# Remainders written over the raw weights, tokens four tiles and input weights two tiles a DMA

## The chip, the cores and the metric

The kernel runs on all eight cores of one Trainium2 chip. Each core has its own TensorE (PE; its weight loads are listed apart, as PEld), VectorE (DVE), ScalarE (ACT), GpSimd (POOL) and SyncE (SP), and sixteen DMA engines. Cores 0 to 3 form one die, cores 4 to 7 the other. The cores do not talk to each other. The time is that of the slowest core in device microseconds.

## The reference, cut to what matters

One encoder layer on 256 tokens of 4096 features: a windowed attention with grouped heads and a SiLU gate, then a per-layer embedding added through a sigmoid gate. `SEQ` is 256, `D_MODEL` 4096, 32 query heads on 8 key heads, all in float32.

```python
h = rms_norm(x, norm_g)
u = h @ w_in                              # 4096 x (2 * 4096 + 2 * 1024)
q, k, v, z = split(u)
q, k = rms_norm(q, q_g), rms_norm(k, k_g)
s = q @ k.T * scale - slopes * distance   # |t - s| <= 128, a sink logit per head
o = softmax(concat(s, sink))[..., :-1] @ v
x = x + (o * silu(z)) @ w_out             # 4096 x 4096
gate = sigmoid(rms_norm(x, ple_norm_g) @ ple_w_gate)   # 4096 x 4096
x = x + (p @ ple_w_proj) * gate
```

## The kernel before

**Division.** A core owns 64 of the 256 tokens (four groups) and half of the output features (two halves). It computes keys and values for all 256 tokens, queries and gates for its own 64. It therefore reads all of `w_in` and half of `w_out`, `ple_w_gate` and `ple_w_proj`, each once, as a stream.

**Precision.** TensorE multiplies in a rounded format. Every float32 weight tile is therefore split: ScalarE copies it rounded into `w_hi` (function `hi`, L420), VectorE subtracts and writes the remainder into `w_lo` (`lo`, L587), and TensorE multiplies the activations' top part by both and their remainder by `w_hi` (functions `both`, L770 and L771, and `keys_values`, L780 to L782). Tokens are split the same way, scaled with the norm's gains `g1` (L424 on ScalarE, L591 and L593 on VectorE).

**Units.** The stream is a list of 456 units (`make_units`). The input weights go in four phases of 32 rows `kt` (128 features each): a row has a unit `a` of 1024 columns (keys, values, a part of the queries; 8 matmuls) and a unit `b` of 1536 columns (the rest of the queries, gates; 6 matmuls), in the order a0, b0, a1, b1 and so on. Then come 128 units of `w_out` and 76 of `w_gate` and `w_proj`, mostly of 1024 columns. Every engine walks the units in this order; work of the attention is threaded in between by unit number. In phase 0 a token tile (128 features x 256 tokens) is loaded, split and squared ahead of each row.

**Rings.** The raw weights land in `raw_w`, a ring of 11,264 columns; `w_hi` and `w_lo` are rings of 5,120 columns. The function `ring` lays the units out ahead of time and says for each after how many finished units its place is free (`RAW_AFTER`, `W_AFTER`). SP issues the loads in order and waits for a place until VectorE has made the remainder of what stood there; ScalarE waits for a place in `w_hi` until TensorE is through with the unit (`unit_done`):

```python
if RAW_AFTER[u] > 0:
    sp.wait_ge(lo_done, RAW_AFTER[u])
sp.dma_start(raw(u), source(unit)).then_inc(raw_in[u % RAW_SEMS], 16)
```

Token tiles land in a ring of eight slots in `S` and `kvs`, which the attention uses later; SP waits before a slot is loaded again for VectorE, and for GpSimd's square (L350, L352) and its copy of the own tokens to `xo` (L348). `xo` is later added to the output sums by matmuls against an identity (`add_x`, L793). The gains `g1` come by a DMA of ScalarE (L528).

Of the kernel before, what the change touches and what calls it, by code (L numbers as in the profile page):

```python
# [53 lines left out]
RAW_COLS, W_COLS = 11264, 5120  # L54
X_RING = 8
# [66 lines left out]
def ring(cols):  # L122

    at, after, held, start = [], [], [], 0
    for u, unit in enumerate(UNITS):
        if start + unit.cols > cols:
            start = 0
        end = start + unit.cols
        under = [v for v in held if at[v] < end and start < at[v] + UNITS[v].cols]
        at.append(start)  # L130
        after.append(max([v + 1 for v in under] + after[-1:], default=0))
        held = [v for v in held if v not in under] + [u]
        start = end
    return at, after


RAW_AT, RAW_AFTER = ring(RAW_COLS)
W_AT, W_AFTER = ring(W_COLS)
RAW_SEMS = max(u - after for u, after in enumerate(RAW_AFTER)) + 1
# [6 lines left out]
def encoder_layer(nc, xT, w_a, w_b, w_out, w_gate, w_proj, pT, g1T, g2T, q_gT, k_gT, sink, key_pos, own_pos, out):  # L146
    ctx = ExitStack()
    with ctx:
# [18 lines left out]
        raw_w = sb("raw_w", [P, RAW_COLS])  # L167
        w_hi, w_lo = sb("w_hi", [P, W_COLS], F32R), sb("w_lo", [P, W_COLS], F32R)
# [28 lines left out]

        def x_st(kt):

            slot = kt % X_RING  # L200
            return S[:, slot, :] if slot < 4 else kvs[:, (slot - 4) // 2, (slot % 2) * SEQ:(slot % 2 + 1) * SEQ]
# [3 lines left out]
        g1, g2 = sb("g1", [P, KT]), sb("g2", [P, KT])  # L205
        qg, kg = sb("qg", [P, 1]), sb("kg", [P, 1])
# [88 lines left out]
        def _(sp):  # L295
            def source(unit):
                if unit.kind == "a":
                    return w_a[unit.part, unit.kt]
                if unit.kind == "b":
                    return w_b[unit.part, unit.kt]  # L300
# [15 lines left out]
            for u, unit in enumerate(UNITS):  # L316
                if unit.kind == "a" and unit.part == 0:
                    kt = unit.kt
                    if kt >= X_RING:

                        sp.wait_ge(x_lo, kt - X_RING + 1)
                        sp.wait_ge(x_squared, kt - X_RING + 1)
                        sp.wait_ge(x_kept, kt - X_RING + 1)
                    sp.dma_start(x_st(kt), xT[kt]).then_inc(x_in[kt % X_RING], 16)
                if RAW_AFTER[u] > 0:
                    sp.wait_ge(lo_done, RAW_AFTER[u])
                sp.dma_start(raw(u), source(unit)).then_inc(raw_in[u % RAW_SEMS], 16)
                if u == FIRST["gate", 1] + STORE_AFTER:
# [8 lines left out]
        def _(pool):  # L337
# [7 lines left out]
            for kt in range(KT):  # L345
                pool.wait_ge(x_in[kt % X_RING], 16 * (kt // X_RING + 1))
# [68 lines left out]
        def _(act):  # L415
            def hi(u):
                act.wait_ge(raw_in[u % RAW_SEMS], 16 * (u // RAW_SEMS + 1))
# [4 lines left out]
            def token_hi(kt):  # L422
                act.wait_ge(x_in[kt % X_RING], 16 * (kt // X_RING + 1))
# [104 lines left out]
            act.dma_start(g1[:, :], g1T).then_inc(g1_in, 16)  # L528
            act.wait_ge(g1_in, 16)
# [54 lines left out]
        def _(dve):  # L584
# [140 lines left out]
            dve.wait_ge(g1_in, 16)  # L725
# [41 lines left out]
        def _(pe):  # L767
# [19 lines left out]
            def add_x(part, sub):  # L787
# [132 lines left out]

            for u, unit in enumerate(UNITS):
# [89 lines left out]
```

## Time and profile before

| what | value |
|---|---|
| median of 3 runs | 850.88 us (849.53 to 851.86) |
| the profiled execution | 858.62 us |
| its span on the slowest core (7) | 856.8 us |
| spans of the eight cores | 849.7 to 856.8 us |
| busy share PE, DVE, ACT, POOL | 85%, 84%, 71%, 29% |
| DMA | 276.07 MB, mean 322 GB/s |

The profile is of one execution, on the slowest core unless another is named. Busy times of the matrix engine overlap, since matmuls are pipelined. A share of DMA is the mean busy share of the sixteen engines; it tells that they have work, not how fast they get on. PEclk is the granted share of TensorE's clock.

### The profile page before, as it was taken

Reading aid. Unit: us, or ns where it says so; the run is one execution under the profiler, and the core shown is the slowest. Engines: PE = TensorE matmul, PEld = TensorE weight load, DVE = VectorE, ACT = ScalarE, POOL = GpSimd, SP = SyncE. Lnnn points to the kernel's source line nnn. Section 1 sums busy time; section 2 is a strip of 40 time slices with the busy share of each in tenths; the row PEclk is TensorE's granted clock in tenths of the full one; section 3 lists DMA queues with packets and bytes.
Section 4 is the critical chain, followed back from the end, with each engine's and each line's share of the span. In section 5 each row is a group of like instructions: output and inputs, shape, how many; then the busy total and the mean of one; then the engine's idle time right before and its main releaser. Section 6 shows DMA issues by size and latency. Waiting matters only on the chain.

```text
span 856.8 us, 8530 instructions; the slowest of 8 cores (849.7 to 856.8 us)
## 1 busy us (share of the span) xinstructions
PE 728.9 (85%) x2886; PEld 521.1 (61%) x2886; DVE 715.5 (84%) x686; ACT 610.8 (71%) x693; POOL 246.8 (29%) x189
## 2 busy tenths in 40 slices
PE   4877887899999899999899999887787787777687
PEld 3555555688777688777687777565464454444354
DVE  5989999978888878887978878979778788888786
ACT  4666667776776867776866776877866687767665
POOL 3656777154041064041072041062300000000310
PEclk9999999988899888899988899999999999999989
DMA  8999999999999999999999999999999999999993
GB/s 267 321 304 315 327 321 336 330 339 332 333 327 340 332 333 326 339 341 315 342 338 326 341 318 337 335 330 334 297 337 331 320 346 319 338 313 341 317 325 125
DMA packets 71868, 276.07 MB, mean 322 GB/s; under 512 B 8784, under 2 KB 13264, under 8 KB 71824
## 3 DMA queue, kind: packets, MB, share of 16 engines
q1 hardware_dynamic: 70672, 275.28, 97.4%
q10 hardware_dynamic: 1152, 0.24, 0.3%
q8 instruction: 23, 0.38, 0.2%
q14 instruction: 21, 0.17, 0.1%
HBM read 274.97 MB, written 0.52 MB: 322 GB/s over the span
## 4 chain that ended last, share of the span: by engine, by line
DMA 60%; DVE 24%; ACT 9%; PE 4%; issue 2%; SPq 0%; ACTq 0%; DVEq 0%
DMA raw_w<-in_w_b 38%; DVE w_lo L587 20%; DMA raw_w<-in_w_out 15%; ACT w_hi L420 8%; DMA raw_w<-in_w_gate 7%; PE ps L770 1%; PE ps L771 1%; DVE aT L591 1%; DVE qs L619 1%; PE ps L855 1%; PE ps L857 1%; PE ps L856 1%; DVE zs L624 0%; DVE over_aT L693 0%; DVE aT L593 0%
## 5 line engine op out<-in xcount | busy, mean ns | idle before, releaser
L587 DVE TENSOR_TENSOR w_lo<-raw_w,w_hi 128x1024 fp32r<-128x1024 f32 (+1 forms) x456 | 630.7, 1408 | 128.2 <-ACT w_hi L420 126.9
L420 ACT ACTIVATE w_hi<-raw_w 128x1024 fp32r<-128x1024 f32 (+1 forms) x456 | 529.0, 1170 | 230.3 <-DMA raw_w<-in_w_b 122.6
L770 PE MATMUL ps<-w_hi,aT 128*128 128x512 f32 x608 | 261.0, 429 | 37.7 <-DVE w_lo L587 30.4
L771 PE MATMUL ps<-w_lo,aT 128*128 128x512 f32 x608 | 250.0, 411 | 0.0
L770 PEld LDWEIGHTS ps<-w_hi,aT 128*128 128x128 f32 x608 | 122.1, 201 | 100.7 <-DVE w_lo L587 69.8
L770 PE MATMUL ps<-w_hi,goS 128*128 128x512 f32 x256 | 113.4, 443 | 42.8 <-DVE w_lo L587 40.0
L780 PE MATMUL ps<-w_hi,aT 128*128 128x512 f32 x256 | 109.6, 428 | 37.3 <-DVE w_lo L587 33.9
L771 PEld LDWEIGHTS ps<-w_lo,aT 128*128 128x128 f32 x608 | 122.4, 201 | 22.2
L782 PE MATMUL ps<-w_hi,aT 128*128 128x512 f32 x256 | 104.3, 407 | 0.0
L781 PE MATMUL ps<-w_lo,aT 128*128 128x512 f32 x256 | 104.1, 406 | 0.0
L770 PEld LDWEIGHTS ps<-w_hi,goS 128*128 128x128 f32 x256 | 48.9, 191 | 90.6 <-DVE w_lo L587 80.1
L771 PE MATMUL ps<-w_lo,goS 128*128 128x512 f32 x256 | 102.5, 401 | 0.0
L780 PEld LDWEIGHTS ps<-w_hi,aT 128*128 128x128 f32 x256 | 50.9, 199 | 66.0 <-issue 43.6
L782 PEld LDWEIGHTS ps<-w_hi,aT 128*128 128x128 f32 x256 | 50.8, 198 | 11.1
L781 PEld LDWEIGHTS ps<-w_lo,aT 128*128 128x128 f32 x256 | 51.2, 200 | 8.5
L771 PEld LDWEIGHTS ps<-w_lo,goS 128*128 128x128 f32 x256 | 49.4, 193 | 6.8
L355 POOL TENSOR_TENSOR over_P<-over_P 128x256 f32<-128x256 f32 x31 | 49.4, 1593 | 2.4
L390 POOL TENSOR_TENSOR zs<-zs,qs 128x512 f32<-128x512 f32 x4 | 5.2, 1298 | 147.3 <-ACT qs L483 147.3
L367 POOL TENSOR_TENSOR rstd<-ss,mhalf 128x8 f32<-128x8 f32 x4 | 6.6, 1662 | 113.7 <-DVE ss L642 113.7
L401 POOL TENSOR_TENSOR p_raw<-p_raw,mhalf 64x1 f32<-64x1 f32 x1 | 1.5, 1490 | 116.3 <-DVE p_raw L711 116.3
L398 POOL TENSOR_TENSOR goS<-kvs,goS 128x512 fp32r<-128x512 f32 x4 | 8.9, 2230 | 80.2 <-ACT goS L490 80.2
L394 POOL TENSOR_SCALAR zs<-zs,rinv 128x128 f32<-128x128 f32 x16 | 30.3, 1909 | 0.4
(128 smaller groups left out, 509.9 us busy)
## 6 DMA issues: line engine op xcount, KB each, us to landing
raw_w<-in_w_b SPq DMA_DIRECT2D x128, 768.0 KB, 12.5
raw_w<-in_w_a SPq DMA_DIRECT2D x128, 512.0 KB, 12.7
raw_w<-in_w_out SPq DMA_DIRECT2D x128, 512.0 KB, 14.7
raw_w<-in_w_gate SPq DMA_DIRECT2D x60, 512.0 KB, 15.2
S<-in_xT SPq DMA_DIRECT2D x16, 128.0 KB, 14.5
kvs<-in_xT SPq DMA_DIRECT2D x16, 128.0 KB, 14.1
raw_w<-in_w_proj SPq DMA_DIRECT2D x4, 512.0 KB, 15.0
raw_w<-in_w_gate SPq DMA_DIRECT2D x8, 256.0 KB, 12.9
```

The costliest lines, as they stand in the source:

```text
L355: pool.tensor_tensor(sq_sum, sq_sum, x_sq[:, kt % 2, :], ALU.add).then_inc(own_squares, 1)
L394: last = pool.tensor_scalar(zs[:, j, :], zs[:, j, :], rinv[:, j:j + 1], None, ALU.mult)
L398: pool.tensor_tensor(goS[:, p * HEADS:(p + 1) * HEADS, 1, :], go.rearrange("q (h t) -> q h t", t=OWN), goS[:, p * HEADS:(p + 1) * HEADS, 0 ...
L420: nc.scalar.activation(split(w_hi, u), raw(u), ACT.Copy).then_inc(hi_done, 1)
L587: nc.vector.tensor_tensor(split(w_lo, u), raw(u), split(w_hi, u).bitcast(F32), ALU.subtract).then_inc(lo_done, 1)
L591: nc.vector.scalar_tensor_tensor(aT_rest[:, kt, :], x_st(kt), g1[:, kt:kt + 1], aT_top[:, kt, :].bitcast(F32), ALU.mult, ALU.subtract)
L619: last = nc.vector.tensor_tensor(qs[hh * OWN:(hh + 1) * OWN], low_heads(2, hh, TOP), q_low[:, hh], ALU.add)
L770: nc.tensor.matmul(ps[:, bank, :], stationary, split(w_hi, u, col, N), start=first, stop=False)
L771: return nc.tensor.matmul(ps[:, bank, :], stationary, split(w_lo, u, col, N), start=False, stop=last)
L780: nc.tensor.matmul(ps[:, t, :], top, whi, start=kt == 0, stop=False)
L781: nc.tensor.matmul(ps[:, t, :], top, wlo, start=False, stop=False)
L782: nc.tensor.matmul(ps[:, t, :], rest, whi, start=False, stop=kt == KT - 1)
```

## The change

**One buffer for raw weights and remainders.** `raw_w` becomes a second name for the memory of `w_lo`, 16,384 columns, so the remainder of a unit is written over its raw weights. A place is then free only when TensorE has multiplied the unit, and SP waits for `unit_done` instead of `lo_done`.

**Double loads.** `make_loads` puts two units of the same kind, `a` of rows `kt` and `kt + 1` or `b` of the same rows, into one DMA, in all phases but for the first four rows of phase 0. For that, features are dealt to tiles anew: four tiles form a block of 512 features, in which partition q holds features 4q to 4q+3, one in each tile. Two tiles of a partition then lie side by side in memory: one row of a DMA is 8 KB (`a`) or 12 KB (`b`) long, and the next row of the same DMA begins 16 or 24 KB behind its beginning. `ring` now lays out loads and frees one when its last unit is done.

**Tokens in blocks of four.** From tile 4 on, four token tiles come in one DMA with rows of 4 KB, into `S` and `kvs` in turn.

**What follows from the new order of features.** The gains `g1` arrive in the old order; TensorE picks them apart by four small matmuls and VectorE puts them together by four copies, before the first token is scaled. `add_x` writes its sums with a stride of four columns.

```diff
-RAW_COLS, W_COLS = 11264, 5120
-X_RING = 8
+RAW_COLS, W_COLS = 16384, 5120
+X_BLOCK = 4
+PAIR_ALL = False
...
+def make_loads():
+    loads, taken = [], set()
     for u, unit in enumerate(UNITS):
+        if u in taken:
+            continue
+        together = [u]
+        if unit.kind in "ab" and unit.kt % 2 == 0 and (unit.part or unit.kt >= X_BLOCK):
+            together.append(u + 2)
...
+def ring(cols, groups):
+    at, after, held, start = {}, [], [], 0
+    for units in groups:
+        width = sum(UNITS[u].cols for u in units)
+        if start + width > cols:
             start = 0
+        end = start + width
+        under = [h for h in held if h[0] < end and start < h[1]]
+        after.append(max([h[2] + 1 for h in under] + after[-1:], default=0))
+        held = [h for h in held if h not in under] + [(start, end, max(units))]
...
-        raw_w = sb("raw_w", [P, RAW_COLS])
-        w_hi, w_lo = sb("w_hi", [P, W_COLS], F32R), sb("w_lo", [P, W_COLS], F32R)
+        raw_w = sb_over("raw_w", RAW_COLS)
+        w_lo, w_hi = sb("w_lo", [P, RAW_COLS], F32R), sb("w_hi", [P, W_COLS], F32R)
...
-            start = W_AT[u] + first
+            start = (W_AT[u] if w is w_hi else RAW_AT[u]) + first
...
+                if unit.kind in "ab":
+                    rows = (w_a if unit.kind == "a" else w_b)[unit.part].rearrange("k p c -> (k p) c")
+                    rows = rows.rearrange("(m q i) c -> m q i c", q=P, i=X_BLOCK)
+                    i = unit.kt % X_BLOCK
+                    return rows[unit.kt // X_BLOCK, :, i:i + count]
...
+                        if m >= 2:
+                            sp.wait_ge(x_lo, X_BLOCK * (m - 1))
+                            sp.wait_ge(x_squared, X_BLOCK * (m - 1))
+                            sp.wait_ge(x_kept, X_BLOCK * (m - 1))
+                        sp.dma_start(x_block(m), blocks[m].rearrange("q i s -> q (i s)")).then_inc(x_in[m % 2], 16)
+                if RAW_AFTER[n] > 0:
+                    sp.wait_ge(unit_done, RAW_AFTER[n])
...
-            act.wait_ge(g1_in, 16)
+            act.wait_ge(g1_ready, 1)
...
+            dve.wait_ge(g1_picked, 1)
+            per_block = P // X_BLOCK
+            for s in range(X_BLOCK):
+                last = nc.vector.tensor_copy(
+                    g1[s * per_block:(s + 1) * per_block, :].rearrange("q (m i) -> q m i", i=X_BLOCK),
+                    ps[0:per_block, ATT_A, 0:X_BLOCK * KT].rearrange("q (i m s) -> q m i s", i=X_BLOCK, s=X_BLOCK)[:, :, :, s])
...
-                    for k in range(N // P):
-                        nc.tensor.matmul(ps[TOP, 4 * part + b, k * P:(k + 1) * P], xo[:, 16 * part + 4 * b + k, :], ident[:, :],
+                    columns = ps[TOP, 4 * part + b, :].rearrange("t (q i) -> t i q", i=X_BLOCK)
+                    for k in range(X_BLOCK):
+                        nc.tensor.matmul(columns[:, k], xo[:, 16 * part + 4 * b + k, :], ident[:, :],
                                          start=False, stop=False)
...
+            for i in range(X_BLOCK):
+                last = nc.tensor.matmul(ps[0:P // X_BLOCK, ATT_A, i * KT:(i + 1) * KT],
+                                        ident[:, :].rearrange("q (t i) -> q i t", i=X_BLOCK)[:, i], g1_rows,
+                                        start=True, stop=True)
```

**SP in phase 0.** SP's queue of DMAs before, at rows `kt` 4 and 5 of phase 0 (`in_xT` tokens, `in_w_a` and `in_w_b` weights; in brackets the semaphores waited for):

```order
L324 DMA kvs<-in_xT 128x256
L327 DMA raw_w<-in_w_a 128x1024
L327 DMA raw_w<-in_w_b 128x1536 [waits lo_done]
L324 DMA kvs<-in_xT 128x256
L327 DMA raw_w<-in_w_a 128x1024 [waits lo_done]
```

The same queue after, from row `kt` 4 to the tokens of rows 8 to 11:

```order
L375 DMA kvs<-in_xT 128x1024
L382 DMA raw_w<-in_w_a 128x2048
L382 DMA raw_w<-in_w_b 128x3072
L382 DMA raw_w<-in_w_a 128x2048 [waits unit_done]
L382 DMA raw_w<-in_w_b 128x3072 [waits unit_done]
L375 DMA S<-in_xT 128x1024 [waits x_kept,x_squared,x_lo]
```

One token DMA stands where four stood, four weight DMAs where eight stood, and the first wait of the ring comes after row 5 instead of row 4 and is for TensorE. In all, SP has 154 instructions instead of 299.

**VectorE at the start.** Its first instructions before (`slopes` constants, then the first token and the first weights; `x_hi` is ScalarE's copy of the token):

```order
L723 MEMSET slopes 64x1 x32
L591 SCALAR_TENSOR_TENSOR aT<-S,g1,aT 128x256 [waits x_hi,g1_in]
L593 SCALAR_TENSOR_TENSOR aT<-S,g1,aT 128x64
L587 TENSOR_TENSOR w_lo<-raw_w,w_hi 128x1024 [waits hi_done]
L587 TENSOR_TENSOR w_lo<-raw_w,w_hi 128x1536 [waits hi_done]
```

And after:

```order
L779 MEMSET slopes 64x1 x32
L785 COPY g1<-ps 32x32 [waits g1_picked]
L785 COPY g1<-ps 32x32 x3
L647 SCALAR_TENSOR_TENSOR aT<-S,g1,aT 128x256 [waits x_hi,g1_ready]
L649 SCALAR_TENSOR_TENSOR aT<-S,g1,aT 128x64
L643 TENSOR_TENSOR w_lo<-raw_w,w_hi 128x1024 [waits hi_done]
L643 TENSOR_TENSOR w_lo<-raw_w,w_hi 128x1536 [waits hi_done]
```

Four copies that wait for TensorE's pick of the gains come ahead of the first token; the rest of the order is as it was.

## Rows read from the trace of the kernel before

**Rows 1.** The page, span in 40 slices: busy tenths of DMA, then totals.
```profile
DMA  8999999999999999999999999999999999999993
DMA packets 71868, 276.07 MB, mean 322 GB/s; under 512 B 8784, under 2 KB 13264, under 8 KB 71824
```

**Rows 2.** The page, chain of work that ended last: shares of the span.
```profile
DMA 60%; DVE 24%; ACT 9%; PE 4%; issue 2%; SPq 0%; ACTq 0%; DVEq 0%
```

**Rows 3.** DMA issues of core 7, 160 to 530 us: count, size, us to landing.
```profile
raw_w<-in_w_b SPq DMA_DIRECT2D x91, 768.0 KB, 12.3
```

**Rows 4.** Stages of core 7: stretch and length, then busy us as headed.
```profile
core 7: us, PE busy (x) PEld busy (x) DVE busy (x) ACT busy (x) POOL busy (x), PEclk, DMA share, GB/s
...
25.00:50.00 25.00, 20.29 (x78) 13.86 (x78) 20.86 (x20) 14.18 (x15) 16.32 (x17) 1.00 0.97 301
50.00:75.00 25.00, 17.31 (x64) 12.27 (x63) 23.01 (x27) 16.85 (x19) 16.08 (x17) 0.93 1.01 318
75.00:100.00 25.00, 22.43 (x84) 16.31 (x84) 24.80 (x24) 16.24 (x17) 17.95 (x17) 0.93 1.00 327
100.00:150.00 50.00, 40.48 (x156) 27.83 (x157) 47.81 (x46) 33.71 (x35) 36.41 (x35) 1.00 0.99 329
160.00:530.00 370.00, 352.42 (x1454) 276.98 (x1455) 306.87 (x261) 272.39 (x306) 106.08 (x58) 0.91 1.00 333
550.00:740.00 190.00, 150.15 (x604) 97.00 (x604) 155.62 (x150) 141.03 (x171) 29.15 (x19) 0.98 1.00 327
595.00:625.00 30.00, 19.64 (x72) 11.73 (x72) 20.91 (x25) 22.36 (x31) 7.39 (x5) 1.00 0.98 302
```

**Rows 5.** Cores: us from first to last instruction, mean granted clock.
```profile
core 0: 856.1 us, clock 0.904
...
core 7: 856.8 us, clock 0.947
```

**Rows 6.** Waits of core 7, 160 to 530 us: total us, times, longest.
```profile
ACT w_hi L420 <- DMA raw_w<-in_w_b: 83.0, 74, 2.2
```

**Rows 7.** Waits of core 0, 160 to 530 us: total us, times, longest.
```profile
ACT w_hi L420 <- PE ps L771: 88.5, 142, 2.9
```

**Rows 8.** Stages of core 0, columns as in rows 4.
```profile
25.00:50.00 25.00, 20.53 (x79) 13.56 (x77) 22.43 (x22) 15.72 (x17) 16.61 (x16) 1.00 0.96 297
...
75.00:100.00 25.00, 21.79 (x84) 14.58 (x82) 25.00 (x25) 16.59 (x18) 16.45 (x18) 1.00 1.01 331
100.00:150.00 50.00, 41.55 (x162) 29.09 (x163) 49.35 (x47) 32.86 (x34) 40.35 (x34) 1.00 1.00 324
160.00:530.00 370.00, 363.46 (x1448) 302.28 (x1447) 306.59 (x260) 275.81 (x305) 100.22 (x58) 0.82 1.00 333
```

**Rows 9.** Timeline of TensorE, core 0, around 205 us: start, us, instruction.
```profile
205.15 0.43 PE L771 MATMUL ps<-w_lo,aT 128*128 128x512 f32 x1
205.41 0.43 PE L770 MATMUL ps<-w_hi,aT 128*128 128x512 f32 x1
```

**Rows 10.** The page, DMA issues of the input weights: count, size, us to landing.
```profile
raw_w<-in_w_b SPq DMA_DIRECT2D x128, 768.0 KB, 12.5
raw_w<-in_w_a SPq DMA_DIRECT2D x128, 512.0 KB, 12.7
```

**Rows 11.** Groups by line, core 0, 300 to 520 us: busy, mean ns | idle before.
```profile
L770 PE MATMUL ps<-w_hi,aT 128*128 128x512 f32 x224 | 97.1, 434 | 2.1 <-DVE qs L619 1.3 <-DVE zs L624 0.8
...
L780 PE MATMUL ps<-w_hi,aT 128*128 128x512 f32 x113 | 49.2, 436 | 0.8 <-ACT kvs L436 0.8
```

**Rows 12.** Waits of SP's queue, core 7, whole span: us, times, longest.
```profile
SPq L327 <- DVE w_lo L587: 645.5, 437, 5.0
```

**Rows 13.** DMA issues of core 0, 160 to 530 us: count, size, us to landing.
```profile
raw_w<-in_w_b SPq DMA_DIRECT2D x91, 768.0 KB, 10.5
```

**Rows 14.** Line 793 on core 7: ns minimum/median/maximum, first and last start.
```profile
L793 PE MATMUL ps<-ident,xo x64: 272/273/323, 560.3 to 706.2; 128*64 128x128 f32 x64
```

**Rows 15.** Timeline of core 7 from the start: start us, us, instruction, idle before.
```profile
5.09 0.51 ACT L424 ACTIVATE aT<-S,g 128x256 fp32r<-128x256 f32 x1
...
5.70 0.48 DVE L591 SCALAR_TENSOR_TENSOR aT<-S,g,aT 128x256 fp32r<-128x256 f32 x1 [1.84 <-ACT aT L424]
...
7.98 1.06 ACT L420 ACTIVATE w_hi<-raw_w 128x1024 fp32r<-128x1024 f32 x1 [2.38 <-DMA raw_w<-in_w_a]
```

More of the change, by code:

```diff
@@ L119 @@
 UNITS, FIRST = make_units()
-def ring(cols):
-    at, after, held, start = [], [], [], 0
+def make_loads():
+    loads, taken = [], set()
     for u, unit in enumerate(UNITS):
-        if start + unit.cols > cols:
-            start = 0
[L128 to L133, printed above, removed]
+        if u in taken:
[3 more added lines that the diff above has]
+            together.append(u + 2)
+        elif PAIR_ALL and unit.kind == "out" and unit.part == 0:
+            together.append(u + 1)
+        elif PAIR_ALL and unit.kind == "out" and unit.kt % 2 == 0:
+            together.append(u + 1)
+        loads.append(tuple(together))
+        taken |= set(together)
+    return loads
+LOADS = make_loads()
+UNIT_ORDER = [(u,) for u in range(len(UNITS))]
+def ring(cols, groups):
[3 more added lines that the diff above has]
+        if start + width > cols:
+            start = 0
+        end = start + width
+        under = [h for h in held if h[0] < end and start < h[1]]
+        after.append(max([h[2] + 1 for h in under] + after[-1:], default=0))
+        held = [h for h in held if h not in under] + [(start, end, max(units))]
+        for u in units:
+            at[u] = start
+            start += UNITS[u].cols
     return at, after
-RAW_AT, RAW_AFTER = ring(RAW_COLS)
-W_AT, W_AFTER = ring(W_COLS)
-RAW_SEMS = max(u - after for u, after in enumerate(RAW_AFTER)) + 1
+RAW_AT, RAW_AFTER = ring(RAW_COLS, LOADS)
+W_AT, W_AFTER = ring(W_COLS, UNIT_ORDER)
+LOAD_OF = {u: n for n, units in enumerate(LOADS) for u in units}
+RAW_SEMS = max(n - min(LOAD_OF[u] for u in range(after, len(UNITS))) for n, after in enumerate(RAW_AFTER)) + 1
 PIECES = {0: [(0, 0, N, 0), (1, 0, N, N)], 1: [(2, 0, N, 2 * N)],
@@ L196, in encoder_layer, with x_block, x_here @@
         z_low = S[0:OWN, :, :].rearrange("q j s -> q (j s)").rearrange("q (h j d) -> q h j d", h=2, d=HEAD_DIM)
+        def x_block(m):
+            return kvs[:, :, :].rearrange("q t c -> q (t c)") if m % 2 else S[:, :, :].rearrange("q j s -> q (j s)")
         def x_st(kt):
-            slot = kt % X_RING
-            return S[:, slot, :] if slot < 4 else kvs[:, (slot - 4) // 2, (slot % 2) * SEQ:(slot % 2 + 1) * SEQ]
+            return x_block(kt // X_BLOCK)[:, kt % X_BLOCK * SEQ:(kt % X_BLOCK + 1) * SEQ]
+        def x_here(engine, kt):
+            m = kt // X_BLOCK
+            if m == 0:
+                engine.wait_ge(x_first[kt], 16)
+            else:
+                engine.wait_ge(x_in[m % 2], 16 * ((m + m % 2) // 2))
         dist = sb("dist", [P, SEQ])
@@ L295, in _, with source @@
         def _(sp):
[L296 to L300, printed above, removed]
+            def source(unit, count):
+                if unit.kind in "ab":
[3 more added lines that the diff above has]
+                    return rows[unit.kt // X_BLOCK, :, i:i + count]
                 if unit.kind == "out":
```

47 lines of the change are left out of this document (30 added, 17 removed).

## The prediction

> **What bounds the kernel now.** I read the page's slices first. The DMA line stands at 9 in every slice but the first and the last [rows 1]: the sixteen DMA engines have work all the time, so 275 MB over the rate they get is most of the span. The chain of waits [rows 2] gives 60% to DMA, 24% to VectorE and 9% to ScalarE. The reader should not take this for a latency problem: each link is "a load lands, its top half is copied, its remainder is made, the next load may start", and while that goes on some 12 us of other loads are queued [rows 3].
>
> The table by stage, core 7 [rows 4], then shows where the rate is lost. From 160 to 530 us (input weights of phases 1 to 3) DMA share is 1.00 at 333 GB/s. From 550 to 740 us (output weights) it is 1.00 at 327. In phase 0, which loads tokens too, it runs 301, 318, 327 and 329. So phase 0 falls short most, in its first half.
>
> The cores come next, because the time is that of the slowest. Cores 0 and 7 end within 0.7 us of each other [rows 5], but for different reasons. On core 7 ScalarE waits 83.0 us on the b loads in 160 to 530 [rows 6]. On core 0 it waits 88.5 us on TensorE instead [rows 7]. There TensorE is busy 363.46 of 370 us at a mean granted clock of 0.82, so between its levels of 1.2 and 2.4 GHz [rows 8], and its matmuls start 0.26 us apart without a gap [rows 9]. One row of input weights needs 14 of them, 3.7 us, plus attention; DMA needs (512 + 768) KB [rows 10] = 1.31 MB at 333 GB/s, 3.9 us. **Two engines are at their limit at once**: core 7 would gain from faster loads, core 0 almost not. In 300 to 520 us the only idle time that core 0's multiplications show is 2.1 + 0.8 us [rows 11], and all of it is waiting for sums at the phase end.
>
> **The change part by part.** Durations are those of the profiled execution, 858.62 us (span 856.8); the median of the runs shown is 850.88, 0.991 of it.
>
> *Tokens four tiles a DMA.* 28 of 32 token loads become 7, their rows 4 KB instead of 1 KB. What this could give back is phase 0's shortfall against 333 GB/s [rows 4]: 2.4 us in 25 to 50, 1.1 in 50 to 75, 0.5 in 75 to 100, 0.6 in 100 to 150, together 4.6. What is late next is VectorE: busy 24.80 of 25 and 47.81 of 50 us on core 7 [rows 4], 25.00 and 49.35 on core 0 [rows 8]. So from 75 us on nothing comes back; before that the larger piece does. Bounds 0 and -4.6; I take -2.5.
>
> *Input weights two tiles a DMA.* Rows of 4 and 6 KB become 8 and 12 KB, and 256 loads become 132. No row shows such a load. From one side: a 4 KB row at 327 GB/s takes 12.5 ns, a mean row of 5 KB at 333 takes 15.4; 1 KB more costs 2.85 ns, so 10 KB would take 29.6 ns, 346 GB/s, and the 370 us would shrink by 13.9 us. From the other side: the interleaved layout makes one load read every other 8 (or 12) KB piece of a block. The lowest rate of a full queue, 318 GB/s in 50 to 75 us [rows 4], would add 17.5 us. The nearest row is the stage's own 333. A gain must also pass core 0, where TensorE is full: a faster queue there can only stand fuller when the output weights begin, and what would have landed by then is at most the 5.0 us that remain in flight there (next part). Between 0 and -5 on that core I take -2.
>
> HBM Reference (the Trainium skill, section Specifications) gives a core about 358 GB/s when both cores of a pair stream; the trace has 333. By it, an estimate, the 370 us could become 344 on a core that only DMA holds back; on core 0 it would still be the -5 above.
>
> *Places freed by TensorE.* SP's wait for VectorE (645.5 us in 437 waits [rows 12]) turns into a wait for the matmuls of the unit. The rings hold 16,384 columns in both kernels (11,264 + 5,120 before). Three double pairs of 5,120 fill only 15,360. When TensorE lags, ScalarE may be 5,120 columns ahead of it; that leaves 10,240 for loads instead of 11,264, 0.52 MB (a column is 128 x 4 bytes) or 1.6 us less at 333 GB/s, and a double load frees its place only with its second unit, up to one row of weights or 3.9 us later. Of the 10.5 us in flight on core 0 [rows 13], 5.0 remain. What is queued behind the wait on SP is only later loads, and the tokens of the next block, whose own conditions are met earlier. The 2.9 us that TensorE stands at a phase end [rows 11] fit into 5.0. If nothing were left, three phase ends would cost 8.7. Bounds 0 and +8.7; I take +1, for a queue that runs short once or twice.
>
> *Output and gate weights* stay one unit a load, but with 16 places instead of 11. In 595 to 625 us the rate is 302 with share 0.98 [rows 4]: 2.3 us under 327. A longer queue covers the share's part, 0.02 x 30 = 0.6. Bounds 0 and -2.3; I take -0.5.
>
> *Small parts, at nothing.* Residual tokens go to PSUM with a stride: 64 matmuls at 273 ns [rows 14]; twice as long they cost 17.5 us, inside 39.9 us in which TensorE is idle from 550 to 740 [rows 4]. The gains of the norm now pass TensorE and VectorE: four matmuls of at most 0.27 us [rows 14] and four copies of at most the 0.48 us of the 128x256 step [rows 15], 3.0 us behind the moment (5.09 at the latest) when the gains are there. The first token then ends at 8.6 and the first weight tile, which landed at 7.98, is 0.6 us late; loads are queued behind it, so the rate does not see it. VectorE writes as much as before, only elsewhere. If that cover is gone, these parts cost 0.6 us.
>
> Sum: -2.5 - 2 + 1 - 0.5 = -4.0. From 858.62 to 854.6, times 0.991: **847 us**.
>
> **The rivals.**
> *Larger reads are faster.* For it: 333 against 327 GB/s for longer rows. Against: on core 7 both stages have a full queue, and two stages differ in more than row length. It gives core 7 -2.5 - 13.9 = -16, but core 0 only -2.5 - 5 - 0.5 = -8; the slowest core decides: 850.6 profiled, 843 us. If core 0's granted clock came near core 7's 0.91 [rows 4], it would follow core 7, -2.5 - 13.9 + 1 - 0.5 = -15.9, to 835; no row shows how the clock answers to more work, so I give this case 839 to 844.
>
> *Hidden anyway.* VectorE holds phase 0 and TensorE phases 1 to 3 on core 0; output weights keep their form. Then only the 0.5 us is left, or the +1 eats it: 850 to 851 us. For it: the rows of core 0. Against: 0.96 of share in its 25 to 50 us [rows 8], where neither is full.
>
> *Scattered reads are slower.* Slower than before, one mechanism: one load takes 8 KB of every 16 KB (12 of every 24), so successive pieces of one engine no longer adjoin, in all double loads, some 90 us of phase 0 and the 370 of phases 1 to 3. At 327 instead of 333 GB/s those 460 us cost 8.4. With -2.5 + 1 - 0.5 that is +6.4 profiled, 857 us. It decides as soon as the rate falls by more than 0.4% (2.0 of 460 us). For it: nothing in the trace shows such reads. Against: the pieces are longer than any row now.
>
> DMA: Bandwidth & Descriptors (the Trainium skill, section Latency and other measured facts) has copies slowing with the row pitch, 207 GB/s at 512 KiB against 164 at 2 MiB. The double loads' pitch is 16 and 24 KB, which no run here shows; by its ratio of 207 to the full 214, an estimate, the 460 us would grow by 15, and the time would be 864.
>
> *The queue runs dry.* TensorE's pauses reach the loads now. Price: up to +8.7 less 3, +6, about 856 us. For it: the 5.0 us that remain rest on medians. Against: where TensorE lags, it is itself the bound and a pause of DMA costs nothing.
>
> **How the numbers follow.** Forecast (844 to 850) 0.42; larger reads faster (839 to 844) 0.18; hidden anyway 0.18; scattered reads slower 0.14; the queue runs dry 0.08. What a measurement of this kernel can tell from no change is about 0.3%, 2.6 us: faster means under 848.3, slower over 853.4. Faster: 0.33 of the forecast, the 0.18 of larger reads, 0.04 of hidden: 0.55. Slower: most of the last two, 0.21. Same: 0.24. Range: 839 to 857; the forecast's own is 844 to 850.
>
> **What would show it.** Forecast right: 25 to 50 us rises from 301 toward 320 GB/s; 160 to 530 us stays at 331 to 337 with a share of 1.00; core 0's ScalarE still waits on TensorE there. Larger reads: 340 GB/s or more on the cores of the less throttled die, with DMA share falling below 1.00 on core 0. Scattered reads: share 1.00 at under 331. A dry queue: share under 0.99 just behind the phase ends, where ScalarE copies the keys' sums out (L436), with SP waiting for matmuls. Hidden: VectorE's busy share in phase 0 and the waits on TensorE unchanged, the rate too. The forecast is wrong if the weight stage's rate moves by more than 1% either way.

## The result, and the profile after

The changed kernel takes 861.31 us (median of 4 runs, 860.18 to 861.79) against 851.37 of before beside it (849.53 to 852.20): ratio 1.0109, 95% interval 1.0088 to 1.0131. The forecast was 847 us, with a range of 839 to 857. The prediction was wrong, in its sign too.

The page of the changed kernel (slowest core, span 858.4 us): busy tenths of DMA, its totals, and the chain's shares, to set beside [rows 1] and [rows 2].

```profile
DMA  8999999999999999999999999999999999999993
DMA packets 50987, 276.05 MB, mean 322 GB/s; under 512 B 6464, under 2 KB 7360, under 8 KB 35072
...
DMA 54%; PE 21%; DVE 16%; ACT 7%; issue 2%; SPq 0%; ACTq 0%; DVEq 0%
```

Packets are down from 71,868 to 50,987, as meant. The queue still stands at 9 throughout, and the chain is still mostly DMA, but 21% of it are now TensorE's (4% before), as SP now waits for places that TensorE frees.

The double loads in the page's DMA issues: count, size, us to landing ([rows 10]).

```profile
raw_w<-in_w_b SPq DMA_DIRECT2D x62, 1536.0 KB, 14.9
raw_w<-in_w_a SPq DMA_DIRECT2D x62, 1024.0 KB, 11.7
```

The stages of core 7, columns as in [rows 4].

```profile
core 7: us, PE busy (x) PEld busy (x) DVE busy (x) ACT busy (x) POOL busy (x), PEclk, DMA share, GB/s
25.00:50.00 25.00, 17.26 (x62) 13.11 (x62) 17.41 (x20) 14.08 (x16) 12.73 (x17) 0.86 1.00 323
...
160.00:530.00 370.00, 338.24 (x1474) 262.50 (x1474) 311.76 (x266) 273.30 (x314) 109.85 (x58) 0.99 0.99 336
550.00:740.00 190.00, 156.34 (x630) 101.88 (x629) 161.55 (x156) 145.00 (x173) 31.86 (x19) 0.97 1.00 334
```

Read by itself, this table says success: 323 GB/s where the forecast wanted 320, 336 instead of 333, 334 instead of 327. But core 7 is the core that ends first here, at 841.0 us; the slowest ends at 858.4. And traces of before and after that were taken apart can't be set beside each other so finely: when both kernels ran side by side, the gain in the output weights was gone. Core 5, 550 to 740 us, first before, then after:

```profile
550.00:740.00 190.00, 151.16 (x605) 97.07 (x604) 158.01 (x152) 144.08 (x178) 28.59 (x19) 0.98 1.00 327
550.00:740.00 190.00, 155.19 (x624) 100.18 (x622) 162.70 (x157) 144.76 (x183) 30.73 (x19) 0.98 1.00 327
```

Both 327. What follows therefore compares traces of kernels that ran on the same chip in one session, and says so where it can't. In a second session of both kernels before takes 864.46 us and the changed kernel 874.82, ratio 1.0114 (1.0088 to 1.0140): another level, the same difference.

Where the time went is in two places. First the start. Core 5 in the second session, 4 to 25 us, before:

```profile
4.00:11.00 7.00, 1.46 (x4) 1.20 (x5) 1.90 (x3) 3.17 (x4) 0.46 (x2) 1.00 0.90 271
11.00:15.00 4.00, 3.69 (x10) 2.45 (x9) 3.21 (x4) 2.21 (x3) 3.05 (x3) 1.00 1.00 319
15.00:20.00 5.00, 3.99 (x17) 2.64 (x16) 4.15 (x5) 3.70 (x4) 1.66 (x3) 1.00 1.00 328
20.00:25.00 5.00, 4.10 (x17) 2.61 (x15) 4.80 (x5) 3.32 (x4) 3.19 (x3) 1.00 0.99 333
```

And the changed kernel, same core and stretches:

```profile
4.00:11.00 7.00, 0.66 (x8) 0.56 (x8) 1.49 (x7) 2.85 (x3) 0.81 (x2) 1.00 0.90 152
11.00:15.00 4.00, 2.71 (x7) 2.16 (x8) 1.25 (x2) 1.62 (x2) 1.10 (x3) 1.00 0.96 340
15.00:20.00 5.00, 3.67 (x14) 2.31 (x13) 4.97 (x5) 2.70 (x3) 0.43 (x1) 1.00 0.97 162
20.00:25.00 5.00, 2.36 (x11) 1.61 (x9) 3.29 (x4) 1.57 (x2) 1.86 (x3) 1.00 1.00 290
```

The last columns are the point: the engines are about as busy (0.90 to 1.00 in both), but move 152, 340, 162 and 290 GB/s instead of 271, 319, 328 and 333. Over the eight cores, 1 to 25 us falls from 284 to 226 GB/s on the mean. That is 58 x 24 us = 1.40 MB, 4.2 us at 330 GB/s. In 25 to 160 us the mean rises by 4 GB/s (-1.5 us), in 160 to 530 it falls from 330.1 to 328.9 (+1.3), the output weights have 328.0 instead of 326.8 (-0.7). Together +3.3; the mean span of the eight cores, worked out over the timed runs, rises by 4.2 (859.7 to 863.9). In the two profiled executions themselves it rises by 0.8 only (860.3 to 861.1), so part of the loss is made good after 740 us; the windows tell where rate was lost, and the experiments below what it cost.

Second, the cores of a pair (0 and 1, 2 and 3, and so on) come apart. The changed kernel's spans in the second session, two of the four pairs:

```profile
core 0: 867.8 us, clock 0.961
core 1: 856.0 us, clock 0.974
...
core 4: 854.4 us, clock 0.968
core 5: 867.2 us, clock 0.973
```

The slowest core lies 8.5 us above the mean of its run, against 3.3 before (means over the timed runs). Those 5.2 us are the other half. In this execution the four cores that end late (0, 2, 5, 6, at 865.6 to 867.8 us) are the four that moved 201 to 210 GB/s in their first 25 us; the others moved 243 to 248 and end at 854.4 to 856.6. In the trace of the first session that held for three of the four pairs; the exception is core 4, which moved the most of all in its first 25 us (259 GB/s) and yet ended last.

### The profile page after: what moved, and what is told of

The parts are those of the page before. It is cut to its first block, busy times and chain, and to the rows that moved or that the text cites. A ratio compares the mean times of both kernels' runs of the same rounds, so it can differ in the third digit from the quotient of the medians.

```text
span 858.4 us, 8388 instructions; the slowest of 8 cores (841.0 to 858.4 us)
## 1 busy us (share of the span) xinstructions
PE 715.4 (83%) x2894; PEld 506.4 (59%) x2894; DVE 711.2 (83%) x690; ACT 600.5 (70%) x693; POOL 255.8 (30%) x189
## 2 busy tenths in 40 slices
DMA packets 50987, 276.05 MB, mean 322 GB/s; under 512 B 6464, under 2 KB 7360, under 8 KB 35072
## 4 chain that ended last, share of the span: by engine, by line
DMA 54%; PE 21%; DVE 16%; ACT 7%; issue 2%; SPq 0%; ACTq 0%; DVEq 0%
DMA raw_w<-in_w_b 31%; DMA raw_w<-in_w_out 16%; DVE w_lo L643 12%; PE ps L834 7%; PE ps L835 6%; ACT w_hi L476 6%; DMA raw_w<-in_w_gate 4%; DMA raw_w<-in_w_proj 2%; PE ps L844 2%; PE ps L845 2%; PE ps L846 2%; DVE zs L680 1%; DVE qs L675 1%; DVE aT L647 1%; PE ps L920 0%
## 5 line engine op out<-in xcount | busy, mean ns | idle before, releaser
L476 ACT ACTIVATE w_hi<-raw_w 128x1024 fp32r<-128x1024 f32 (+1 forms) x456 | 522.1, 1167 | 239.9 <-DMA raw_w<-in_w_b 145.5
L834 PE MATMUL ps<-w_hi,aT 128*128 128x512 f32 x608 | 254.1, 418 | 63.4 <-DVE w_lo L643 56.0
L835 PE MATMUL ps<-w_lo,aT 128*128 128x512 f32 x608 | 242.8, 399 | 0.0
L834 PEld LDWEIGHTS ps<-w_hi,aT 128*128 128x128 f32 x608 | 116.4, 191 | 129.9 <-DVE w_lo L643 100.5
L844 PE MATMUL ps<-w_hi,aT 128*128 128x512 f32 x256 | 107.3, 419 | 29.5 <-DVE w_lo L643 24.2
L835 PEld LDWEIGHTS ps<-w_lo,aT 128*128 128x128 f32 x608 | 116.8, 192 | 20.9
L845 PE MATMUL ps<-w_lo,aT 128*128 128x512 f32 x256 | 102.4, 400 | 0.0
L846 PE MATMUL ps<-w_hi,aT 128*128 128x512 f32 x256 | 101.9, 398 | 0.0
L844 PEld LDWEIGHTS ps<-w_hi,aT 128*128 128x128 f32 x256 | 49.5, 193 | 57.2 <-issue 39.9
L846 PEld LDWEIGHTS ps<-w_hi,aT 128*128 128x128 f32 x256 | 49.5, 193 | 11.2
L845 PEld LDWEIGHTS ps<-w_lo,aT 128*128 128x128 f32 x256 | 49.6, 194 | 8.4
L410 POOL TENSOR_TENSOR over_P<-over_P 128x256 f32<-128x256 f32 x31 | 45.0, 1452 | 2.4
L422 POOL TENSOR_TENSOR rstd<-ss,mhalf 128x8 f32<-128x8 f32 x4 | 8.7, 2171 | 112.3 <-DVE ss L698 112.3
L434 POOL TENSOR_SCALAR S<-dist,slopes 128x256 f32<-128x256 f32 x16 | 29.6, 1861 | 0.0
L453 POOL TENSOR_TENSOR goS<-kvs,goS 128x512 fp32r<-128x512 f32 x4 | 6.4, 1597 | 76.7 <-ACT goS L546 76.7
## 6 DMA issues: line engine op xcount, KB each, us to landing
raw_w<-in_w_b SPq DMA_DIRECT2D x62, 1536.0 KB, 14.9
raw_w<-in_w_b SPq DMA_DIRECT2D x4, 768.0 KB, 13.1
```

Of the source, the lines that this page charges most:

```text
L410: pool.tensor_tensor(sq_sum, sq_sum, x_sq[:, kt % 2, :], ALU.add).then_inc(own_squares, 1)
L422: pool.tensor_tensor(rstd[:, :], ss[:, :], mhalf[:, :], ALU.pow).then_inc(rstd_ready, 1)
L434: last = pool.tensor_scalar(S[:, j, :], dist[:, :], slopes[:, p * PAIRS + j:p * PAIRS + j + 1], None, ALU.mult)
L476: nc.scalar.activation(split(w_hi, u), raw(u), ACT.Copy).then_inc(hi_done, 1)
L834: nc.tensor.matmul(ps[:, bank, :], stationary, split(w_hi, u, col, N), start=first, stop=False)
L835: return nc.tensor.matmul(ps[:, bank, :], stationary, split(w_lo, u, col, N), start=False, stop=last)
```

## The experiments

Theory A: what slows is the release of the places by TensorE, a double load at a time. Theory B: what slows is the layout, in which a load reads pieces with gaps between them. Ratios are to before in the same session.

**The ring alone.** Before, with remainders over the raw weights and 16,384 columns.

```diff
-RAW_COLS, W_COLS = 11264, 5120
+RAW_COLS, W_COLS = 16384, 5120
...
-        raw_w = sb("raw_w", [P, RAW_COLS])
-        w_hi, w_lo = sb("w_hi", [P, W_COLS], F32R), sb("w_lo", [P, W_COLS], F32R)
+        raw_w = sb_over("raw_w", RAW_COLS)
+        w_lo, w_hi = sb("w_lo", [P, RAW_COLS], F32R), sb("w_hi", [P, W_COLS], F32R)
...
-                    sp.wait_ge(lo_done, RAW_AFTER[u])
+                    sp.wait_ge(unit_done, RAW_AFTER[u])
```

> Before with the ring alone: remainders over the raw weights, 16,384 columns, places freed by TensorE; loads, layout and tokens as before. Theory A (the place that TensorE frees late lets the queue run dry): the pauses at the phase ends are there with single loads too, the DMA share of 160 to 530 us falls to 0.97 to 0.99, and the time is 854 to 859 us. Theory B (the interleaved layout costs: a slow start, some 4 us, and a little rate behind it): nothing of that is here, the share stays at 1.00 and the output weights gain about 5 us as in the changed kernel (333 to 335 GB/s against 326 to 329): 845 to 849 us. The prediction's own step for the ring said +1 and -0.5: 851 us.

Measured: 851.44 us, ratio 0.9994 (0.9978 to 1.0009). Core 1, 160 to 280 and 400 to 530 us, columns as in [rows 4]:

```profile
160.00:280.00 120.00, 113.77 (x485) 88.02 (x486) 99.95 (x87) 87.70 (x98) 37.94 (x20) 0.97 1.00 336
400.00:530.00 130.00, 120.18 (x507) 90.02 (x506) 108.96 (x91) 95.88 (x108) 34.08 (x19) 0.99 1.00 335
```

Share 1.00 at 335 GB/s: places freed by TensorE cost nothing with single loads. Theory A in its plain form falls. Theory B's 845 to 849 us were missed too: they rested on a gain in the output weights, which traces taken apart had suggested (see below).

**Double loads from the old layout.** The ring, and two tiles a DMA from row 4 on, each tile a block of rows of 4 or 6 KB as before; the two blocks adjoin.

```diff
...
+                    rows = (w_a if unit.kind == "a" else w_b)[unit.part, unit.kt:unit.kt + count]
+                    return rows.rearrange("i p c -> p i c")
...
```

> The ring of the change and weights two tiles a DMA from row 4 on, but from the old layout: rows of 4 and 6 KB, the two tiles of a load adjoin as a whole; tokens as before. Theory A in its form for double loads (a place comes free a row of weights late): share 0.97 to 0.99 in 160 to 530 us, dips at the phase ends, 857 to 862 us. Theory B: as with the ring alone, 845 to 850 us.

Measured: 853.78 us, 1.0024 (1.0007 to 1.0041). Core 1, the same stretches:

```profile
160.00:280.00 120.00, 110.40 (x468) 84.28 (x469) 99.04 (x87) 84.42 (x101) 33.88 (x20) 0.97 0.98 325
400.00:530.00 130.00, 119.01 (x512) 90.07 (x512) 109.68 (x92) 94.27 (x109) 36.14 (x20) 1.00 1.00 335
```

Behind phase 0 the share falls to 0.98 and the rate to 325; later both are as with single loads. So the coarser grain costs some 2.5 us (1.0024 against 0.9994), not 10. The time lies between what the two theories had asked for.

**Blocks of two tiles.** The changed kernel with one number changed, and what follows from it (four places for token blocks instead of two, the residual's stride): a double load now reads 1 or 1.5 MB without a gap. (The single loads at the start are two rows here, which take one piece of every two; in the changed kernel they are four, one piece of every four.)

```diff
-X_BLOCK = 4
+X_BLOCK = 2
...
+            return half[:, m % 2 * X_BLOCK * SEQ:(m % 2 + 1) * X_BLOCK * SEQ]
...
```

> The changed kernel with blocks of two tiles instead of four, for tokens and weights: each double load reads one stretch of 1 or 1.5 MB without gaps, rows of 8 and 12 KB as in the changed kernel, tokens two tiles a DMA. Theory A: release and grain of the loads are those of the changed kernel, 858 to 862 us. Theory B: the gaps in the reads are gone, except in the first four rows, which take every other 4 or 6 KB piece; 846 to 853 us, the rate of 160 to 530 us at 333 GB/s or above.

Measured: 847.26 us, **0.9946** (0.9926 to 0.9965), faster than both kernels. Core 1 again:

```profile
160.00:280.00 120.00, 111.69 (x490) 85.80 (x489) 102.82 (x90) 87.17 (x101) 36.19 (x20) 1.00 0.98 332
400.00:530.00 130.00, 120.75 (x520) 93.29 (x519) 111.03 (x94) 96.08 (x111) 34.58 (x19) 0.99 1.00 341
```

The share of 0.98 behind phase 0 is there too, so the grain's cost stays; but 400 to 530 us runs 341 GB/s, where the ring alone and the double loads of short rows have 335. Longer rows are faster when nothing is left out between them. Theory B held.

**The first rows.** The changed kernel, its first four rows loaded two tiles a DMA as well.

```diff
-        if unit.kind in "ab" and unit.kt % 2 == 0 and (unit.part or unit.kt >= X_BLOCK):
+        if unit.kind in "ab" and unit.kt % 2 == 0:
...
```

> The changed kernel with the first four rows loaded two tiles a DMA too, so that no load there takes one 4 KB piece of every 16 KB. Theory B: 4 to 11 us moves about 280 GB/s instead of 178, the 25 us mark stands at 6.5 MB or more instead of 5.6, and 3 to 4 us come back: 856 to 858 us. Theory A: the start is made good later anyway or limits nothing; the pauses at the phase ends decide: 860 to 862 us.

Measured: 857.05 us, 1.0069 (1.0043 to 1.0094), as theory B had it, and some 4 us less than the changed kernel's 1.0109 and 1.0114 (measured in other sessions). In 1 to 25 us the eight cores move 282 GB/s on the mean (226 to 237 in the changed kernel's two traces). The rest of the loss is still there: 160 to 530 us has 329.0 on the mean of the cores, against 338.4 with blocks of two on the same chip; 9.4 of 338.4 over 370 us is 10.3 us, and the times lie 9.8 apart. Core 1, blocks of two first, then this kernel:

```profile
160.00:530.00 370.00, 343.50 (x1482) 263.49 (x1481) 315.00 (x268) 272.64 (x315) 107.94 (x58) 0.99 0.99 338
160.00:530.00 370.00, 342.32 (x1451) 271.93 (x1450) 306.41 (x262) 270.49 (x309) 101.08 (x58) 0.94 0.98 329
```

About 3 of the 9.4 GB/s are share (0.984 against 0.992 on the mean of the cores): with gaps the queue runs dry more often. The rest is the lower rate of engines that have work.

**Before and after once more**, for the traces of the section above.

> The kernel before once more, for a profile beside the experiments' own (their chip granted TensorE a mean clock of 0.98, the profile of before shows 0.89 to 0.95). If the ring's gain in the output weights (332 GB/s against 326 to 329) is real, before shows 326 to 329 again; if it was a difference between chips, before shows 332 too. Ratio 1.000 in either case, mean span of the eight cores 847 us.

> The changed kernel once more, beside the experiments: ratio 1.009 to 1.013. Theory B says that the eight cores' mean span is 850 to 852 us against 847 of before and that the slowest core adds 8 us more (the two cores of a pair end about 10 us apart); theory A (only the release of the places) has no reason for the difference between the cores of a pair.

Measured: 1.0014 (1.0000 to 1.0027) for before against itself, which shows how little a difference of 0.1% means; 1.0114 for the changed kernel, whose mean span lies 4.2 us above before's and whose pairs end 10.4 us apart on the mean, as theory B had it. The output weights of before have 325 to 328 on this chip, those of the other kernels here 327 to 330: the ring's gain there is no more than the mean's 1.2 GB/s, 0.7 us.

**Larger gaps.** The changed kernel's layout, but every input weight tile by itself: one 4 KB piece of every 16 KB, 6 of 24.

```diff
-        if unit.kind in "ab" and unit.kt % 2 == 0 and (unit.part or unit.kt >= X_BLOCK):
+        if False:
```

> The changed kernel with every input weight tile loaded by itself: one 4 KB piece of every 16 KB (6 of 24), so the largest gaps, with places that come free one tile at a time as in the ring alone. Theory B (gaps in the reads cost): slower than the changed kernel, 862 to 870 us, or at least well above the ring alone (851.4), with the rate of 160 to 530 us under 331 GB/s or a share under 0.99 and a slow start. Theory A (the grain of the double loads costs): the grain is gone, share 1.00, 849 to 853 us.

Measured: 898.07 us, 1.0399 (1.0364 to 1.0435), more than theory B had asked for. In 160 to 530 us the cores have 309.5 GB/s on the mean, against 330.1 of before on the same chip, whose rows are as long.

**No gaps from the start.** Blocks of two, the first two rows two tiles a DMA.

> Blocks of two tiles, and the first two rows loaded two tiles a DMA as well, so that no input weight is read with gaps anywhere. Theory B: the 25 us mark gains up to 2 us on the version with two single rows, 844 to 847 us. The rival: the first load then lands later (1 MB instead of 0.5), and TensorE and VectorE begin 2 to 3 us later with nothing to make it good: 847 to 850 us.

Measured: 860.93 us against 864.46, 0.9960 (0.9944 to 0.9975): no difference to two single rows (0.9946) that can be told, so neither theory B's further gain nor the rival's later start is shown. It ran side by side with the three kernels before it. Core 5, 160 to 530 us, in the order before, changed, larger gaps, no gaps:

```profile
160.00:530.00 370.00, 337.00 (x1439) 251.59 (x1438) 303.30 (x261) 270.19 (x306) 102.00 (x57) 1.00 1.00 329
160.00:530.00 370.00, 330.62 (x1422) 255.16 (x1422) 305.30 (x264) 264.16 (x306) 105.37 (x59) 0.99 0.98 325
160.00:530.00 370.00, 325.59 (x1356) 248.68 (x1356) 291.39 (x254) 258.44 (x295) 90.13 (x56) 0.97 0.99 309
160.00:530.00 370.00, 338.56 (x1464) 261.23 (x1463) 309.76 (x264) 269.10 (x311) 104.97 (x58) 0.99 1.00 335
```

The reader is to see share and rate at the row's end: 1.00 and 329, 0.98 and 325, 0.99 and **309**, 1.00 and 335. With larger gaps the engines are nearly as busy as ever and simply move less. Small parts aside, that kernel differs from the ring alone by the layout and the token loads only, and the latter cost nothing (below).

**Smaller gaps.** Blocks of two, every input weight tile by itself: 4 KB of every 8, 6 of 12.

> Blocks of two tiles, every input weight tile loaded by itself: one 4 KB piece of every 8 KB (6 of 12), tokens two tiles a DMA. With one piece of every 16 KB (24) the ratio was 1.040, with whole rows (the ring alone) 0.9994. If the gaps cost by their number and width: between them, 1.010 to 1.025, rate of 160 to 530 us at 315 to 325 GB/s. If any gap costs the same: 1.035 to 1.045. If the cost is that of the 16 or 24 KB step alone: 1.000 to 1.003.

Measured: 873.69 us, 1.0242 (1.0203 to 1.0281). The time lies where it was asked for gaps that cost by their number and width; the rate does not, as 160 to 530 us has 331.2 GB/s on the mean of the cores and not 315 to 325. With no gaps and tokens four tiles a DMA (below) it is 337.2 in the same session: 6.0 of 337.2 over 370 us is 6.6 us. Core 5, no gaps first, then this kernel:

```profile
160.00:530.00 370.00, 343.60 (x1460) 264.09 (x1459) 310.00 (x264) 270.10 (x309) 108.66 (x58) 0.97 0.98 333
160.00:530.00 370.00, 330.80 (x1427) 254.21 (x1426) 302.63 (x259) 269.00 (x305) 104.33 (x60) 0.99 0.99 328
```

Part of the 6.0 is row length: the ring alone, with the same 4 and 6 KB rows and no gaps, has 335.0 (on another chip), which leaves 3.8 GB/s or 4.2 us to the gaps. And the slowest core lies 13.1 us above the mean of its run, against 4.3 with no gaps. So gaps cost twice, by rate and by pairs that come apart, the two terms of the changed kernel; here the second is the larger.

**Tokens.** Blocks of two for the weights, tokens one tile a DMA and four tiles a DMA (blocks of two have them two at a time). The edit for one tile is shown; the kernel with four also loads its first two rows two tiles a DMA.

```diff
-                        sp.dma_start(x_block(m), blocks[m].rearrange("q i s -> q (i s)")).then_inc(x_in[m % 4], 16)
+                        for i in range(X_BLOCK):
+                            sp.dma_start(x_block(m)[:, i * SEQ:(i + 1) * SEQ], blocks[m, :, i]).then_inc(x_in[m % 4], 16)
...
```

> Blocks of two tiles for the input weights as in the 847 us version, but each token tile loaded by itself (rows of 1 KB, two loads issued where one was). The prediction's token step says that whole token blocks give 0 to -4.6 us in 25 to 100 us, so this gives them back: ratio 0.997 to 1.000, with the first 100 us at 310 to 320 GB/s. Theory B in its plain form (the weights alone decide): 0.994 to 0.996, no difference to the version with token pairs (0.9946).

> No input weight read with gaps (blocks of two, the first rows two tiles a DMA), and tokens four tiles a DMA as in the changed kernel, rows of 2 x 2 KB. If the four-tile token loads (1 MB less in the ring's rhythm, 2 KB rows) are part of what made the changed kernel slow, 0.999 to 1.004; if only the gaps did, 0.994 to 0.997, as the version with tokens two tiles a DMA (0.996).

Measured: 0.9937 (0.9913 to 0.9960) with one, 0.9946 with two (above; 0.9960 without single rows), 0.9952 (0.9927 to 0.9977) with four. That is theory B's plain form: the size of the token loads makes no difference that can be measured, and four tiles a DMA isn't what slowed the changed kernel.

**The old rings.** No gaps, but 11,264 raw columns freed by VectorE and 5,120 for the remainders, as before.

```diff
-RAW_COLS, W_COLS = 16384, 5120
+RAW_COLS, W_COLS = 11264, 5120
...
-                    sp.wait_ge(unit_done, RAW_AFTER[n])
+                    sp.wait_ge(lo_done, RAW_AFTER[n])
```

> The version without gaps, with the rings of the kernel before: 11,264 raw columns freed by VectorE and 5,120 for the remainders. Only two double pairs (10,240 columns) fit. If places freed by TensorE were a burden for double loads (theory A), this is faster than 0.996; if the larger ring is what lets double loads work at all, the queue holds at most 5.2 MB less what is in work, its share in 160 to 530 us falls under 0.98 and the ratio is 1.000 to 1.015.

Measured: 880.99 us, 1.0337 (1.0312 to 1.0363). Core 5, 160 to 530 us, and SP's wait (us, times, longest):

```profile
160.00:530.00 370.00, 326.05 (x1361) 249.12 (x1361) 291.92 (x251) 253.18 (x297) 98.28 (x57) 0.96 0.94 315
```

```profile
SPq L384 <- DVE w_lo L645: 723.2, 312, 14.9
```

Share 0.94 over the whole stage, and a ratio well above the 1.015 that was asked at most: with two double pairs in flight the queue runs dry again and again. The larger ring, whose places TensorE frees, gives nothing by itself (0.9994), but it is what lets double loads pay (0.9952 against 1.0337 in one session, with tokens four and two tiles a DMA).

## Why the prediction was wrong, point by point

**What bounds the kernel.** DMA does; that held. What didn't hold is "core 0 almost not". The waits of ScalarE on core 0, 160 to 530 us, in the changed kernel, against 88.5 us on TensorE in [rows 7]:

```profile
ACT w_hi L476 <- DMA raw_w<-in_w_b: 82.5, 37, 3.9
ACT w_hi L476 <- PE ps L835: 13.8, 24, 2.4
```

The same stretch and core in the second trace of before, its row of the stages and its wait:

```profile
160.00:530.00 370.00, 336.76 (x1431) 253.41 (x1430) 301.79 (x258) 268.75 (x304) 102.16 (x57) 0.99 1.00 328
ACT w_hi L420 <- PE ps L771: 4.8, 6, 1.1
```

TensorE's granted clock is 0.99 there, near the upper of its two levels, not 0.82 [rows 8], and 4.8 us of waits on TensorE are left without any change to the kernel. So the cap of 5 us on core 0, which pulled the double-load term down, belonged to one profiled execution.

**Tokens, -2.5.** Measured 0. Phase 0's shortfall was real, but not owed to the token loads' size. The sign that the prediction gave for it, 320 GB/s in 25 to 50 us, was seen (323 on core 7) and proved nothing: in the trace of before that stretch lies between 295 and 324 from core to core.

**Double loads, -2.** This is the step that failed: the term of the sum for the input weights, -2, measured about +10. It priced row length and layout apart from each other, and then chose the stage's old rate of 333 between them; the four rows that stay single loads, and now read one piece in four, it put at nothing without a reason. Measured: longer rows without gaps are worth -4 (0.9946 against 0.9994 of the ring alone) although their grain costs +2.5; the gaps in the double loads cost +10 (1.0069 against 0.9946 in one session), the gaps of the four single rows at the start +4 more. -4 + 10 + 4 is the +10 of the result. Counted by spans, the gaps in the double loads add 8.2 us to the mean of the cores (850.1 against 841.9) and 2.1 to the slowest core's distance from it (5.5 against 3.4). The single rows, compared over two sessions, add 0.9 to the mean (from 3.2 above before to 4.2) and 2.9 to the distance (8.5): this suggests that most of what the slow start itself loses is made good, and that what stays is cores that end apart.

The rival of the scattered reads named the mechanism, with 0.14. Its price of 8.4 us is near the first of the two costs; it lacked the start, whose single loads read one piece in four, and it lacked the pairs of cores. Its "against", that pieces are longer than any row before, is not borne out: in the larger and smaller gaps (1.040 and 1.024) pieces as long as the old rows cost, and in the first rows' kernel pieces of 8 and 12 KB do (329.0 against 338.4 GB/s).

The signs that the prediction named did not tell the cases apart. A weight stage that moves by more than 1% was to show the forecast wrong; on the mean of the cores it went from 333.5 to 331.4 GB/s in the first session and from 330.1 to 328.9 in the second. The sign of scattered reads, share 1.00 at under 331, did not come either: the share is 0.98 in both. Only the dry queue's sign came, 0.98 in 160 to 280 us with SP waiting for matmuls. Longer rows and gaps nearly cancel in that rate, and the prediction had no term for the start of the weights or for cores that end apart.

DMA: Bandwidth & Descriptors (the Trainium skill, section Latency and other measured facts) has copies slow down with the pitch of their rows, 207 GB/s at 512 KiB against a full 214; the prediction's estimate by it was 864 us. At 16 and 24 KB the runs here have a ratio of the same size for double loads, 329.0 to 338.4 GB/s, and a lower one for single tiles, 309.5 to 330.1. That 864 came nearer the result than the sum is luck in part: the changed kernel's rate in 160 to 530 us fell by 0.4% only, and the start and the spread of the cores did the rest.

**Places freed by TensorE, +1.** With single loads 0, with double loads +2.5: more than was taken, and inside the bounds of 0 and +8.7. The rival of the dry queue acts as well. The changed kernel's issues by SP, core 5 in the second session, at the first phase end (start, us, instruction):

```profile
168.46 0.33 SPq L382 DMA_DIRECT2D raw_w<-in_w_a  x1
169.82 0.33 SPq L382 DMA_DIRECT2D raw_w<-in_w_b  x1
181.76 0.33 SPq L382 DMA_DIRECT2D raw_w<-in_w_a  x1
183.75 0.33 SPq L382 DMA_DIRECT2D raw_w<-in_w_b  x1
```

Its stages there, and below them 178 to 182 us of the kernel with no gaps (same core and session):

```profile
172.00:174.00 2.00, 0.66 (x3) 0.30 (x2) 1.96 (x4) 2.00 (x4) 0.00 (x0) 1.00 0.89 360
174.00:176.00 2.00, 1.23 (x6) 0.86 (x5) 1.96 (x3) 2.00 (x5) 0.00 (x0) 1.00 1.05 444
176.00:178.00 2.00, 2.00 (x10) 1.78 (x8) 1.81 (x2) 1.21 (x4) 0.00 (x0) 0.52 1.04 436
178.00:182.00 4.00, 4.00 (x11) 3.13 (x12) 3.18 (x5) 1.08 (x4) 1.98 (x1) 0.50 0.26 101
182.00:186.00 4.00, 4.00 (x17) 3.25 (x16) 1.89 (x2) 3.30 (x7) 0.00 (x0) 0.89 0.76 244
```

```profile
178.00:182.00 4.00, 4.00 (x19) 3.34 (x18) 3.73 (x6) 3.00 (x4) 1.16 (x1) 1.00 0.96 316
```

For 11.9 us (169.82 to 181.76) nothing is issued. A double load of b takes 14.9 us to land in this kernel, but that is the time of its last part; in 178 to 182 us the engines are busy 0.26 of the time, in the next 4 us 0.76, and 0.74 x 4 + 0.24 x 4 = 3.9 us are lost. TensorE, for which SP waits, was busy only 1.89 us from 172 to 176; then its granted clock is 0.50, its lower level, and it starts 11 matmuls in 178 to 182 us. With no gaps it has 1.00 there and starts 19; SP's pause is 9.4 us long (158.40 to 167.76), and the share stays at 0.92 or more. So the pause alone empties nothing; on this core the slower TensorE came on top. SP's waits turned from VectorE [rows 12] to TensorE as foretold, with the longest at 14.0 us instead of 5.0 (core 7: total, times, longest):

```profile
SPq L382 <- PE ps L835: 590.9, 263, 14.0
```

The "5.0 us that remain" didn't reach there. What the prediction lacked here is the other side: that double loads without the ring would starve, which makes the ring worth far more than its own +1.

**Output weights, -0.5.** 0.7 us on the mean of the cores, side by side: about as said, and too little to be told from nothing.

**Small parts, 0.** The residual tokens with a stride take what they took [rows 14]:

```profile
L858 PE MATMUL ps<-ident,xo x64: 272/273/323, 554.2 to 694.0; 128*64 128x128 f32 x64
```

What the gains' way over TensorE and VectorE costs at the start was not measured by itself.

**The chances.** 0.21 for slower was the smallest of the three, and the range ended 4 us below the result. The choice in the layout (four tiles to a block, two to a load) should have been asked first: a load that takes half of a block.

## What stays open

Why gaps cost. The traces show that the engines are busy and move less, not what the memory does. Nor is it shown why one core of a pair stays behind, mostly the one that starts with the lower rate: the first phase end explains some of it (3.9 us lost on core 5 there, and in 160 to 280 us the late four cores move 315 to 320 GB/s, the others 327 to 334), not why the rates part in the first 25 us.

## What to carry to other kernels

When loads are made larger, ask of each DMA whether all that it reads adjoins in memory, over the partitions too, and not only how long its rows are: blocks of as many tiles as one load takes gained 0.5%, blocks of twice as many lost 1.1%, with the same rows, rings and count of loads in the weight stages. Count the exceptions (the few single loads at the start) in the same way. And compare every core, side by side on one chip: the time is the slowest core's, and a table of the fastest one looked like a success.

## What was not expected of the hardware

- Of the tiles of one block, read one after the other at the start, the first and third go slowly and the second and fourth fast. On core 5 in the second session ScalarE, which waits for each, starts on the four rows' b tiles at 13.4, 17.3, 25.5 and 30.5 us in the changed kernel, 3.9, 8.2 and 5.1 us apart, and at 10.3, 15.1, 19.2 and 23.9 us before, 4.2 to 4.8 apart. The windows above show the same as rates: 152, 340, 162 and 290 GB/s.
- With gaps the two cores of a pair come apart. Over the timed runs a pair's ends lie 2.5 to 4.4 us apart on the mean in the kernels that read with gaps in two rows or nowhere, 7.4 with gaps in the double loads alone, 10.4 in the changed kernel (9.4 in the first session), 12.7 and 15.9 with every tile read singly out of blocks of four and two. The old rings, without gaps but with a dry queue, have 6.9, so gaps are not the only cause. The slowest core lies 3.0 to 5.6, 5.5, 8.5, 13.2 and 13.1 us above the mean of its run (old rings 7.8).
- 8 and 12 KB rows that adjoin run 338.4 GB/s on the mean of eight cores in 160 to 530 us, 4 and 6 KB rows 335.0 on the same chip. HBM Reference (the Trainium skill, section Specifications (TRN2)) has 358 for a core when both of a pair stream; no core had more than 340 over that stretch here.
